# Attention heads in pairs: one QK operation for two heads, and a new order of QK, softmax and PV

## The chip, the cores and the metric

The kernel runs on the 8 cores of one Trainium2 chip. Each core works on its own pair of sequences, one of the prompt batch (4096 tokens) and one of the sample batch (8192 tokens), and the cores exchange nothing. The metric is the device time of the slowest core in microseconds (us).

## The reference

One encoder layer with two parallel attention branches, cut to what matters here:

```python
h = rmsnorm(x)
qa, ka, va, za, qb, kb, vb, zb, ga, gb = split(h @ w_in)       # 1024 -> 5376
oa = neighbourhood_attention(rms(qa), rms(ka), va, rpb) * silu(za)   # 8 heads of 64, on a grid 64 wide
ob = window_gqa_attention(rms(qb), rms(kb), vb, t5, sink) * silu(zb) # 8 heads of 64, 2 KV heads, |i-j| <= 128
y = x + (sigmoid(ga) * (oa @ w_o_a) + sigmoid(gb) * (ob @ w_o_b)) @ w_out
```

Branch A lets each query see a window of 8 rows by 16 columns of the grid; branch B sees the 128 tokens on either side. Both add a bias to the scores before the softmax.

## The kernel before, in words

The tokens are worked on in tiles of 128 (two rows of the grid): 32 tiles of the prompt sequence, then 64 of the sample sequence, 96 in all. All weights stay in SBUF as bf16; they are loaded, cast and scaled in the first 260 us.

Four generators issue the work of a tile; each yields between steps, and `run_all` (line 711) gives the steps of all four one common order. A generator of n - 1 yields has n steps, and step j stands at (j + 0.5) / n of the tile's span (0.72 of it for F and Gq). Every engine then runs its own instructions strictly in the order in which they were issued, and waits on semaphores for the others. In round t these run together:

- `At(t)` (line 604): attention of tile t, 16 heads (0 to 7 are branch A, 8 to 15 branch B), with the first heads of tile t + 1 at its end.
- `Gb(t - 1)` (line 616): the tail of the tile before. The z projections (tanh on ScalarE, the z product on VectorE, lines 622 to 635), transposes, then four times a gate projection and an o-projection (line 653) with a merge product on VectorE (line 658), the sum on GpSimd (line 662), transposes, two w_out projections (line 675) and the store.
- `Gq(t + 1)` (line 574): the q projections of the next tile, their statistics (ScalarE line 582, VectorE line 583, GpSimd) and the q transposes.
- `F(t + 4)` (line 409): the norm of a tile further on, its transposes (line 428), its v and k projections, the k statistics and the k transposes.

All projections of 8 matmuls with 512 columns are issued by `proj_chunk` (line 380), all bf16 transposes by `transposes_bf` (line 397), and their banks are emptied by `evac_T` (lines 404 and 406).

Attention of a head has three operations. `qk` (line 525) makes one matmul for each block of 128 keys, 5 blocks for an inner tile in branch A and 3 in branch B. A head has 64 channels, so the matmul reads 64 of the 128 partitions: the lower half for an even head, the upper for an odd one. `softmax` (lines 535 and 540) adds the bias table to the scores in PSUM on VectorE and takes the Exp on ScalarE, which writes pT in SBUF. `pv` (line 551) multiplies pT with the values into a part of bank 4; after every fourth head VectorE normalises the four heads and so empties this bank (lines 560 to 567).

PSUM has 8 banks. The scores have two buffers of two banks each (banks 0 and 1, banks 2 and 3); head h uses buffer h mod 2. Bank 4 takes the PV outputs, banks 5 and 6 the projections in turn, bank 7 the transposes. A bank's readers are ordered among themselves as well, so the ScalarE and the VectorE reader of one bank follow each other.

The order within `At` before the change: step j issues the softmax of head j + 1, the PV of head j, and the QK of head j + 2. Between two steps stand the projection steps of the other generators.

Of the kernel before, what the change touches and what calls it, by code (L numbers as in the profile page):

```python
# [192 lines left out]
def a_plan(i, T):  # L193
    if T < 6:
        raise ValueError("sequence too short")
    if 2 <= i <= T - 3:
        return list(range(i - 2, i + 3)), [(2, 7)]
    if i == 0:
        return [0, 1, 2, 3], [(4, 6), (7, 9)]
    if i == 1:  # L200
        return [0, 1, 2, 3], [(3, 6), (7, 8)]
    if i == T - 2:
        return list(range(T - 4, T)), [(1, 2), (3, 6)]
    return list(range(T - 4, T)), [(0, 2), (3, 5)]


def build_program(seq_tiles, dbg=None):
# [18 lines left out]
    with ExitStack() as st:  # L226
        S = Sched(nc, st)

        def sb(name, shape, dt):
            return st.enter_context(nc.sbuf_tensor("sb_" + name, shape, dt))  # L230
# [27 lines left out]
        kTa = [sb(f"kTa{i}", [128, 4, 128], BF16) for i in range(KV_R)]  # L258
        va = [sb(f"va{i}", [128, 8, 65], BF16) for i in range(KV_R)]
        kTb = [sb(f"kTb{i}", [128, 2, 128], BF16) for i in range(KV_R)]  # L260
        vb = [sb(f"vb{i}", [128, 2, 65], BF16) for i in range(KV_R)]
        kTa_r = [Res(f"kTa{i}") for i in range(KV_R)]
        va_r = [Res(f"va{i}") for i in range(KV_R)]
        kTb_r = [Res(f"kTb{i}") for i in range(KV_R)]
# [18 lines left out]
        ps = st.enter_context(nc.psum_tensor("ps", [128, 4096], F32))  # L283
        bank_r = [Res(f"bank{b}", excl=True) for b in range(8)]
        B_S, B_O, B_PJ0, B_PJ1, B_T = 0, 4, 5, 6, 7

        def bank(b, lo=0, hi=512):
            return ps[:, b * 512 + lo: b * 512 + hi]
# [28 lines left out]
        def stage_load(src_ap, n):  # L317
            k = stg_i[0] % len(stg)
            stg_i[0] += 1
            t, r, sem = stg[k]  # L320
            S.op("sp", lambda e: e.dma_start(out=t[:, 0:n], in_=src_ap), writes=[r], dma=sem)
            return t, r
# [12 lines left out]
        for c in range(8):  # L335
            for lo in range(0, D_IN, 1024):
                n = min(1024, D_IN - lo)
                t, r = stage_load(win_d[c * 128:(c + 1) * 128, lo:lo + n], n)
                cast_scaled(win[:, c, lo:lo + n], win_r, t, r, n, gcol[:, c:c + 1], [small_r])
        for c in range(4):  # L340
            t, r = stage_load(woa_d[c * 128:(c + 1) * 128, :], 1024)
            cast_scaled(woa[:, c, :], woa_r, t, r, 1024, 0.5)
            t, r = stage_load(wob_d[c * 128:(c + 1) * 128, :], 1024)
            cast_scaled(wob[:, c, :], wob_r, t, r, 1024, 0.5)
        for c in range(8):
            t, r = stage_load(wout_d[c * 128:(c + 1) * 128, :], 1024)
# [3 lines left out]
        for (dst, dst_r, bd, md, tot) in ((UAf, ua_r, uab_d, uam_d, 8 * N_UA * 128), (TBf, tb_r, tbb_d, tbm_d, 8 * 3 * 128)):  # L350
            for lo in range(0, tot, 1024):
# [3 lines left out]
                which = ("dve", "pool")[(lo // 1024) % 2]  # L355
                S.op(which, lambda e, dst=dst, lo=lo, n=n, t1_=t1_, t2_=t2_: e.tensor_tensor(
                    out=dst[:, lo:lo + n], in0=t1_[:, 0:n], in1=t2_[:, 0:n], op=ALU.add),
                    reads=[r1_, r2_], writes=[dst_r])
# [133 lines left out]
        def att_jobs(t, which):  # L492
            base, i, T = tiles[t]
            on, on_r = onorm[t % 2], onorm_r[t % 2]
            qT, qT_r = qT2[t % 2], qT2_r[t % 2]
            if which == "A":
                J, pieces = a_plan(i, T)
                tab, tab_r = UA, ua_r
            else:
                J = [j for j in (i - 1, i, i + 1) if 0 <= j < T]  # L500
                t0 = J[0] - i + 1
                pieces = [(t0, t0 + len(J))]
                tab, tab_r = TB, tb_r
            n = len(J)
            slots = [(base + j) % KV_R for j in J]
            br = 0 if which == "A" else 1

            def sinfo(k):
                sbanks = [B_S + 2 * k] + ([B_S + 2 * k + 1] if n > 4 else [])
                return sbanks, (B_S + 2 * k) * 512  # L510

            def qk(h, k):
                sbanks, soff = sinfo(k)
                half = h % 2
                qc = h // 2 if which == "A" else 4 + h // 2
                kr = [(kTa_r if which == "A" else kTb_r)[s] for s in slots]

                def fqk(e):
                    ins = None
                    for blk, s in enumerate(slots):  # L520
                        if which == "A":
                            lhs = kTa[s][half * 64:(half + 1) * 64, qc, :]
                        else:
                            lhs = kTb[s][half * 64:(half + 1) * 64, h // 4, :]
                        ins = e.matmul(ps[:, soff + blk * 128: soff + (blk + 1) * 128], lhsT=lhs,  # L525
                                       rhs=qT[half * 64:(half + 1) * 64, qc, :], start=True, stop=True)
                    return ins
                S.op("pe", fqk, reads=[*kr, qT_r[0], qT_r[1]], writes=[bank_r[b] for b in sbanks])

            def softmax(h, k):  # L530
                sbanks, soff = sinfo(k)
                col = 0
                for (a0, a1) in pieces:
                    w = (a1 - a0) * 128
                    S.op("dve", lambda e, col=col, w=w, a0=a0, a1=a1: e.tensor_tensor(  # L535
                        out=ps[:, soff + col: soff + col + w], in0=ps[:, soff + col: soff + col + w],
                        in1=tab[:, h, a0 * 128:a1 * 128], op=ALU.add),
                        reads=[bank_r[b] for b in sbanks] + [tab_r], writes=[bank_r[b] for b in sbanks])
                    col += w
                S.op("act", lambda e: e.activation(out=pT[k][:, 0:n * 128], in_=ps[:, soff: soff + n * 128], func=AF.Exp),  # L540
                     reads=[bank_r[b] for b in sbanks], writes=[pT_r[k]])

            def pv(h, k):
                vr = [(va_r if which == "A" else vb_r)[s] for s in slots]
                hh = h % 4

                def fpv(e):
                    ins = None
                    for blk, s in enumerate(slots):
                        rhs = va[s][:, h, :] if which == "A" else vb[s][:, h // 4, :]  # L550
                        ins = e.matmul(bank(B_O, hh * 65, (hh + 1) * 65), lhsT=pT[k][:, blk * 128:(blk + 1) * 128], rhs=rhs,  # L551
                                       start=(blk == 0), stop=(blk == n - 1))
                    return ins
                S.op("pe", fpv, reads=[pT_r[k], *vr], writes=[bank_r[B_O]])
                if hh == 3:
                    g = h // 4
                    ov = bank(B_O, 0, 260).rearrange("p (h d) -> p h d", d=65)
                    rd = rden[:, g * 4:(g + 1) * 4]
                    if which == "A":
                        S.op("dve", lambda e: e.reciprocal(out=rd.unsqueeze(2), in_=ov[:, :, 64:65]),  # L560
                             reads=[bank_r[B_O]], writes=[rden_r])
                    else:
                        S.op("dve", lambda e: e.tensor_tensor(out=rd.unsqueeze(2), in0=ov[:, :, 64:65],
                                                              in1=esink[:, g * 4:(g + 1) * 4].unsqueeze(2), op=ALU.add),
                             reads=[bank_r[B_O], misc_r], writes=[rden_r])
                        S.op("dve", lambda e: e.reciprocal(out=rd, in_=rd), reads=[rden_r], writes=[rden_r])
                    S.op("dve", lambda e: e.tensor_tensor(  # L567
                        out=on[:, br * 512 + g * 256: br * 512 + (g + 1) * 256].rearrange("p (h d) -> p h d", d=64),
                        in0=ov[:, :, 0:64], in1=rd.unsqueeze(2).broadcast_to([128, 4, 64]), op=ALU.mult),
                        reads=[bank_r[B_O], rden_r], writes=[on_r[br]])  # L570

            return [(lambda k, h=h: qk(h, k), lambda k, h=h: softmax(h, k), lambda k, h=h: pv(h, k)) for h in range(8)]

        def Gq(t):
            s6 = t % HT_R
# [20 lines left out]
            yield  # L596

        def at_prologue(t):
            jobs = att_jobs(t, "A")
            jobs[0][0](0)  # L600
            jobs[0][1](0)
            jobs[1][0](1)

        def At(t):
            jobs = att_jobs(t, "A") + att_jobs(t, "B")
            if t + 1 < NT:
                jobs = jobs + att_jobs(t + 1, "A")[0:2]
            for j in range(16):
                if j + 1 < len(jobs):
                    jobs[j + 1][1]((j + 1) % 2)  # L610
                jobs[j][2](j % 2)
                if j + 2 < len(jobs):
                    jobs[j + 2][0](j % 2)
                yield

        def Gb(t):
# [111 lines left out]
        for t in range(min(LEAD, NT)):  # L728
            run_all([(lambda t=t: F(t), 1.0)])
        run_all([(lambda: Gq(0), 1.0)])  # L730
        at_prologue(0)
        dbg_ev = None
        for t in range(NT + 1):
# [60 lines left out]
```

How the kernel before makes its waits and increments, by code:

```python
                def body(e, ops=ops, name=name):  # L118
                    for fn, waits, inc, standalone in ops:
                        if fn is None:
                            for k, v in waits:
                                e.wait_ge(sems[k], v)
                            continue
                        attach = None
                        ws = waits
                        if name in ("act", "dve", "pool") and waits and not standalone:
                            attach = waits[-1]
                            ws = waits[:-1]
                        for k, v in ws:
                            e.wait_ge(sems[k], v)
                        ins = fn(e)
                        if attach is not None:
                            ins._wait_ge(sems[attach[0]], attach[1])
                        ins.then_inc(sems[inc[0]], inc[1])
```

## Time and profile before

| | |
|---|---|
| median of 3 runs | 4864.36 us (4863.64 to 4867.43) |
| profiled execution, its time | 4864.09 us |
| its span (core 5, the slowest; all cores 4851.2 to 4862.6) | 4862.6 us |
| TensorE matmuls busy | 3911.6 us, 80% of the span, 27168 matmuls |
| TensorE weight loads busy | 2060.8 us |
| VectorE busy | 2257.5 us, 46% |
| ScalarE busy | 2145.8 us, 44% |
| GpSimd busy | 1231.2 us, 25% |
| mean granted TensorE clock | 0.922 of full speed |
| DMA | 198.70 MB, 41 GB/s |

The span runs from the first to the last instruction; the time of an execution has a small rest around it (1.5 us here). PE is TensorE's matmul, PEld its weight loads, which run beside matmuls, DVE is VectorE, ACT ScalarE, POOL GpSimd, SP SyncE. Matmuls are pipelined and their ends are modelled, so that the durations of matmuls in a row overlap; in the chain of waits each instruction has only the time by which it carried the chain on.

### The profile page before, as it was taken

The numbers are of one execution on the slowest core, as the hardware profiler recorded it, in microseconds if no ns is written. First come the engines' busy times: TensorE is split into PE (matmuls) and PEld (weight loads), VectorE is DVE, ScalarE is ACT, GpSimd is POOL, SyncE is SP. The second block draws the span as 40 slices with busy tenths as digits, with TensorE's granted clock in tenths as the row PEclk, the third lists the DMA queues.
The fourth block names the chain that finished last, engine by engine and source line by source line (L and its number), as shares of the span: only waits on it lengthen the run. The fifth ranks groups of instructions, "written<-read, shape, count | busy, mean of one in ns | idle before, by whom it ended". The sixth has DMA issues, their size and how long they took to land.

```text
span 4862.6 us, 72276 instructions; the slowest of 8 cores (4851.2 to 4862.6 us)
## 1 busy us (share of the span) xinstructions
PE 3911.6 (80%) x27168; PEld 2060.8 (42%) x27168; DVE 2257.5 (46%) x4320; ACT 2145.8 (44%) x3767; POOL 1231.2 (25%) x1295
## 2 busy tenths in 40 slices
PE   0278888888888888888888888888888888888887
PEld 0134444444444444444444444444444444444443
DVE  1144444444444444444444444544444444444454
ACT  1144444444444444444444444444444444444442
POOL 1222222222222222222222222222222222222221
PEclk9879999999999999999999999999999999999998
DMA  8300101010101011010101010101101010101000
GB/s 268 108 27 27 40 27 40 27 40 27 40 31 36 32 35 36 31 40 27 40 27 40 27 40 31 36 31 36 36 31 36 31 39 28 40 27 40 27 27 31
DMA packets 54624, 198.70 MB, mean 41 GB/s; under 512 B 6032, under 2 KB 7184, under 8 KB 54288
## 3 DMA queue, kind: packets, MB, share of 16 engines
q1 hardware_dynamic: 54288, 194.09, 12.0%
q8 instruction: 227, 3.72, 0.3%
q14 instruction: 109, 0.89, 0.1%
HBM read 143.74 MB, written 50.33 MB: 40 GB/s over the span
## 4 chain that ended last, share of the span: by engine, by line
PE 63%; DVE 16%; ACT 13%; issue 4%; DMA 3%; POOL 1%; ACTq 0%; SPq 0%; DVEq 0%; POOLq 0%
PE ps L380 28%; PE ps L675 11%; PE ps L653 7%; PE ps L525 7%; DVE ps L535 6%; ACT sb_pT L540 5%; PE ps L551 5%; PE ps L397 4%; DVE sb_ssq L583 2%; ACT sb_sq L582 2%; DVE sb_tmp L628 2%; DVE sb_tmp L658 2%; DVE sb_uT L406 2%; ACT sb_tmp L626 1%; PE ps L428 1%
## 5 line engine op out<-in xcount | busy, mean ns | idle before, releaser
L380 PE MATMUL ps<-sb_win,sb_hT 128*128 128x512 bf16 (+1 forms) x8448 | 1914.4, 374 | 4.2 <-DVE sb_hT L436 3.5
L540 ACT ACTIVATE sb_pT<-ps 128x384 bf16<-128x384 f32 (+3 forms) x1536 | 907.6, 591 | 1764.1 <-DVE ps L535 1162.3
L380 PEld LDWEIGHTS ps<-sb_win,sb_hT 128*128 128x128 bf16 x8448 | 781.9, 98 | 822.0 <-issue 38.0
L535 DVE TENSOR_TENSOR ps<-ps,sb_UA 128x640 f32<-128x640 f32 (+3 forms) x832 | 626.2, 763 | 9.0 <-PE ps L525 6.8
L675 PE MATMUL ps<-sb_wout,sb_uT 128*128 128x512 bf16 x1536 | 537.2, 512 | 45.9 <-DVE sb_uT L406 45.9
L551 PE MATMUL ps<-sb_vb,sb_pT 128*128 128x65 bf16 x2272 | 217.2, 208 | 390.7 <-DVE sb_onorm L567 280.5
L388 POOL TENSOR_TENSOR sb_ssq<-sb_ssq,sb_misc 128x10 f32<-128x10 f32 (+1 forms) x192 | 467.0, 2433 | 16.0
L551 PE MATMUL ps<-sb_va,sb_pT 128*128 128x65 bf16 x3776 | 239.0, 193 | 274.1 <-ACT sb_pT L540 264.9
L551 PEld LDWEIGHTS ps<-sb_vb,sb_pT 128*128 128x128 bf16 x2272 | 173.2, 109 | 616.6 <-issue 553.0
L658 DVE SCALAR_TENSOR_TENSOR sb_tmp<-sb_tmp,ps 128x512 f32<-128x512 f32 x384 | 261.3, 681 | 354.2 <-PE ps L653 354.1
L662 POOL TENSOR_TENSOR sb_ubuf<-sb_tmp 128x512 bf16<-128x512 f32 x192 | 242.8, 1265 | 680.6 <-DVE sb_tmp L658 680.6
L535 DVE TENSOR_TENSOR ps<-ps,sb_TB 128x384 f32<-128x384 f32 (+1 forms) x768 | 406.9, 553 | 4.1 <-PE ps L525 1.3
L551 PEld LDWEIGHTS ps<-sb_va,sb_pT 128*128 128x128 bf16 x3776 | 187.8, 97 | 498.2 <-issue 430.1
L628 DVE SCALAR_TENSOR_TENSOR sb_tmp<-ps,sb_stat,sb_onorm 128x512 f32<-128x512 f32 x192 | 144.1, 751 | 511.1 <-ACT sb_tmp L626 511.1
L525 PE MATMUL ps<-sb_qT,sb_kTa 64*128 64x128 bf16 x3776 | 377.6, 234 | 1.2 <-DVE sb_qT L406 1.2
L416 POOL TENSOR_SCALAR sb_stat<-sb_stat 128x1 f32<-128x1 f32 x96 | 18.3, 190 | 1368.6 <-ACT sb_sq L414 1368.6
L645 ACT ACTIVATE sb_tmp<-ps,sb_stat 128x512 f32<-128x512 f32 x384 | 263.4, 686 | 115.7 <-PE ps L551 84.6
L386 POOL TENSOR_SCALAR sb_ssq<-sb_ssq 128x10 f32<-128x10 f32 (+1 forms) x192 | 40.3, 210 | 1071.3 <-DVE sb_ssq L583 980.8
L675 PEld LDWEIGHTS ps<-sb_wout,sb_uT 128*128 128x128 bf16 x1536 | 168.8, 120 | 320.1 <-issue 254.3
L678 DVE TENSOR_TENSOR sb_xr<-ps,sb_xr 128x512 f32<-128x512 f32 x192 | 132.8, 692 | 360.1 <-PE ps L675 301.7
L428 PE MATMUL ps<-sb_small,sb_xf 128*128 128x128 f32 x768 | 129.6, 293 | 176.9 <-DMA sb_xf<-x 166.9
L525 PE MATMUL ps<-sb_qT,sb_kTb 64*128 64x128 bf16 x2272 | 268.1, 226 | 0.0
(89 smaller groups left out, 3872.0 us busy)
## 6 DMA issues: line engine op xcount, KB each, us to landing
sb_xf<-x SPq DMA_DIRECT2D x96, 512.0 KB, 3.3
sb_xr<-x SPq DMA_DIRECT2D x96, 512.0 KB, 3.3
y<-sb_xr SPq DMA_DIRECT2D x96, 512.0 KB, 2.7
sb_xf<-w_in SPq DMA_DIRECT2D x12, 512.0 KB, 6.0
sb_xr<-w_in SPq DMA_DIRECT2D x12, 512.0 KB, 5.7
sb_qf<-w_in SPq DMA_DIRECT2D x8, 512.0 KB, 7.1
sb_sq<-w_in SPq DMA_DIRECT2D x8, 512.0 KB, 6.5
sb_xf<-ua_bias SPq DMA_DIRECT2D x5, 512.0 KB, 5.7
```

The lines of the kernel that those rows point to most:

```text
L380: ins = e.matmul(bank(b, 0, n), lhsT=hT[s6][:, c, :], rhs=win[:, c, col:col + n], start=(c == 0), stop=(c == 7))
L388: S.op("pool", lambda e: e.tensor_tensor(out=ssq_ap, in0=ssq_ap, in1=cm05[:, 0:nheads], op=ALU.pow), reads=[r, misc_r], writes=[r])
L525: ins = e.matmul(ps[:, soff + blk * 128: soff + (blk + 1) * 128], lhsT=lhs, rhs=qT[half * 64:(half + 1) * 64, qc, :], start=True, stop=True)
L535: S.op("dve", lambda e, col=col, w=w, a0=a0, a1=a1: e.tensor_tensor(out=ps[:, soff + col: soff + col + w], in0=ps[:, soff + col: soff + co ...
L540: S.op("act", lambda e: e.activation(out=pT[k][:, 0:n * 128], in_=ps[:, soff: soff + n * 128], func=AF.Exp), reads=[bank_r[b] for b in sba ...
L551: ins = e.matmul(bank(B_O, hh * 65, (hh + 1) * 65), lhsT=pT[k][:, blk * 128:(blk + 1) * 128], rhs=rhs, start=(blk == 0), stop=(blk == n - 1))
L628: S.op("dve", lambda e, b=b, t1=t1, br=br: e.scalar_tensor_tensor(out=t1[:], in0=bank(b), scalar=rstd, in1=on[:, br * 512:(br + 1) * 512], ...
L645: S.op("act", lambda e, b=b, th=th: e.activation(out=th[:], in_=bank(b), func=AF.Tanh, scale=rstdh), reads=[bank_r[b], rstd_r[s6]], writes ...
L653: ins = e.matmul(bank(b2), lhsT=uT[:, br * 4 + c, :], rhs=wo[:, c, nh * 512:(nh + 1) * 512], start=(c == 0), stop=(c == 3))
L658: S.op("dve", lambda e, th=th, m1=m1, b2=b2: e.scalar_tensor_tensor(out=m1[:], in0=th[:], scalar=1.0, in1=bank(b2), op0=ALU.add, op1=ALU.m ...
L662: S.op("pool", lambda e, nh=nh: e.tensor_tensor(out=mbuf[:, nh * 512:(nh + 1) * 512], in0=tmp[1][:], in1=tmp[2][:], op=ALU.add), reads=[tm ...
L675: ins = e.matmul(bank(b), lhsT=mT[:, c, :], rhs=wout[:, c, nh * 512:(nh + 1) * 512], start=(c == 0), stop=(c == 7))
```

## The change

The function `qk_pair` issues the QK matmuls of two heads as one operation: block by block, first the even head (partitions 0 to 63, first score buffer), then the odd head (partitions 64 to 127, second score buffer). `att_jobs` returns 4 pairs for each branch in place of 8 heads. `At` has 16 yields as before: for each of 8 pairs, one step issues the softmax of both heads, and the next step issues the PV of both heads and the QK of the next pair. The prologue issues the QK of the first pair only, without its softmax.

```diff
+            def qk_pair(p):
+                qc = p if which == "A" else 4 + p
+                kr = [(kTa_r if which == "A" else kTb_r)[s] for s in slots]
+                banks = []
+                for k in range(2):
+                    banks += sinfo(k)[0]
+
+                def fqk(e):
+                    ins = None
+                    for blk, s in enumerate(slots):
+                        for half in range(2):
+                            soff = sinfo(half)[1]
+                            if which == "A":
+                                lhs = kTa[s][half * 64:(half + 1) * 64, qc, :]
+                            else:
+                                lhs = kTb[s][half * 64:(half + 1) * 64, (2 * p) // 4, :]
+                            ins = e.matmul(ps[:, soff + blk * 128: soff + (blk + 1) * 128], lhsT=lhs,
+                                           rhs=qT[half * 64:(half + 1) * 64, qc, :], start=True, stop=True)
+                    return ins
+                S.op("pe", fqk, reads=[*kr, qT_r[0], qT_r[1]], writes=[bank_r[b] for b in banks])
...
-            return [(lambda k, h=h: qk(h, k), lambda k, h=h: softmax(h, k), lambda k, h=h: pv(h, k)) for h in range(8)]
+            return [(lambda p=p: qk_pair(p),
+                     lambda p=p: (softmax(2 * p, 0), softmax(2 * p + 1, 1)),
+                     lambda p=p: (pv(2 * p, 0), pv(2 * p + 1, 1))) for p in range(4)]
...
         def at_prologue(t):
-            jobs = att_jobs(t, "A")
-            jobs[0][0](0)
-            jobs[0][1](0)
-            jobs[1][0](1)
+            att_jobs(t, "A")[0][0]()
 
         def At(t):
             jobs = att_jobs(t, "A") + att_jobs(t, "B")
             if t + 1 < NT:
-                jobs = jobs + att_jobs(t + 1, "A")[0:2]
-            for j in range(16):
-                if j + 1 < len(jobs):
-                    jobs[j + 1][1]((j + 1) % 2)
-                jobs[j][2](j % 2)
-                if j + 2 < len(jobs):
-                    jobs[j + 2][0](j % 2)
+                jobs = jobs + att_jobs(t + 1, "A")[0:1]
+            for p in range(8):
+                jobs[p][1]()
+                yield
+                jobs[p][2]()
+                if p + 1 < len(jobs):
+                    jobs[p + 1][0]()
                 yield
```

## Rows read from the trace of the kernel before

**Rows 1.** Busy time by stretch, sum of ten tiles: us, then PE, PEld, DVE, ACT, POOL.

```profile
sum 482.00, PE 407.51 PEld 216.61 DVE 232.89 ACT 224.00 POOL 127.21; mean PE 40.75 PEld 21.66 DVE 23.29 ACT 22.40 POOL 12.72
```

**Rows 2.** What the PV matmuls of line 551 waited for: us, times.

```profile
  ACT sb_pT L540: 374.9, 393
  DVE sb_onorm L567: 280.5, 184
```

**Rows 3.** Chain of waits after the z_a projection: start us, us, what.

```profile
2030.41 0.70 ACT sb_tmp L626
...
2031.21 0.75 DVE sb_tmp L628
2031.96 0.75 DVE ps L535
...
2032.80 0.71 ACT sb_pT L540
...
2033.64 0.31 PE ps L551 x5
2033.95 0.38 PE ps L525 x5
```

**Rows 4.** Chain of waits, from the k projection to the second o-projection.

```profile
2048.14 1.86 PE ps L380 x8
2049.99 0.86 PE ps L653 x4
...
2053.52 0.27 PE ps L525 x3
2053.80 0.98 PE ps L653 x4
```

**Rows 5.** Timeline of TensorE's weight loads, a QK of branch B: start, us, count last.

```profile
2005.53 0.17 PEld L525 LDWEIGHTS ps<-sb_qT,sb_kTb 64*128 64x128 bf16 x3
```

**Rows 6.** Groups of instructions, shapes apart: count, busy us, mean ns, idle before.

```profile
L535 DVE TENSOR_TENSOR ps<-ps,sb_UA 128x640 f32<-128x640 f32 x704 | 572.1, 824 | 0.0
L540 ACT ACTIVATE sb_pT<-ps 128x640 bf16<-128x640 f32 x704 | 496.2, 705 | 1017.2 <-DVE ps L535 465.6 <-DVE sb_rden L563 369.9 <-DVE sb_rden L560 167.5
L535 DVE TENSOR_TENSOR ps<-ps,sb_TB 128x384 f32<-128x384 f32 x736 | 393.9, 558 | 2.7
L540 ACT ACTIVATE sb_pT<-ps 128x384 bf16<-128x384 f32 x736 | 360.9, 491 | 634.5 <-DVE ps L535 632.1
L658 DVE SCALAR_TENSOR_TENSOR sb_tmp<-sb_tmp,ps 128x512 f32<-128x512 f32 x384 | 261.3, 681 | 354.2 <-PE ps L653 354.1
L525 PEld LDWEIGHTS ps<-sb_qT,sb_kTb 64*128 64x128 bf16 x2272 | 129.9, 96 | 42.8
```

**Rows 7.** Timeline of TensorE, waits in branch B: start, us, in brackets the wait.

```profile
2056.17 0.25 PE L551 MATMUL ps<-sb_vb,sb_pT 128*128 128x65 bf16 x3 [1.40 <-DVE sb_onorm L567]
...
2065.91 0.25 PE L551 MATMUL ps<-sb_vb,sb_pT 128*128 128x65 bf16 x3 [1.63 <-DVE sb_onorm L567]
...
2067.56 0.25 PE L551 MATMUL ps<-sb_vb,sb_pT 128*128 128x65 bf16 x3 [1.13 <-ACT sb_pT L540]
...
2070.42 3.57 PE L675 MATMUL ps<-sb_wout,sb_uT 128*128 128x512 bf16 x8 [0.43 <-DVE sb_uT L406]
```

**Rows 8.** Chain of waits at the tile's end, behind the first w_out projection.

```profile
2073.99 0.17 PE ps L551 x3
2074.16 0.63 PE ps L525 x5
2074.79 1.83 PE ps L675 x8
```

**Rows 9.** Busy time by microsecond: PE, PEld, DVE, ACT, POOL, granted clock, DMA.

```profile
2007.00:2008.00 1.00, 0.00 (x0) 0.00 (x0) 0.96 (x4) 0.49 (x1) 0.83 (x2) 1.00 0.00 0
...
2019.00:2020.00 1.00, 0.36 (x6) 0.32 (x6) 0.37 (x1) 0.97 (x2) 0.84 (x1) 1.00 0.00 0
...
2023.00:2024.00 1.00, 1.00 (x3) 0.30 (x2) 0.00 (x0) 0.27 (x1) 0.00 (x0) 0.50 0.00 0
```

## Prediction

> **What bounds the kernel now.** I read the stretches by tile first. Ten consecutive tiles of 128 tokens take 482.00 us, 48.2 each, and TensorE counts as busy for 40.75 of them [rows 1]; the other engines lie far below that. So TensorE sets the pace, and the gain or loss of this change is what it does to TensorE's busy time and to the 7.4 us per tile in which it waits. Next I read what ends these waits before the PV matmuls (line 551): the Exp that makes pT (374.9 us in all) and the normalisation that empties the PV bank (280.5 us) [rows 2]. Together that is 6.8 us per tile over 96 tiles: the waits of TensorE are nearly all in attention. Last I followed the chain of waits through one tile, to see what one such wait is made of. After the z_a projection ends (2030.39) come tanh, the z product on VectorE, the bias add of one head, its Exp, and at 2033.64 the PV of that head, 0.31, then the QK of another, 0.38 [rows 3]. Between tanh and PV TensorE had 1.85 us of projection and an earlier head's PV and QK to do, and then nothing.
>
> **What the change does to the order.** The step counts stay 16 yields, so each attention step keeps its place among the projection steps. Before, step j held the softmax of head j+1, the PV of head j and the QK of head j+2: TensorE got 16 small portions, each head's QK, softmax and PV one step apart. After, an even step holds the softmax of two heads and nothing for TensorE, an odd step holds two PVs and the QK of the next two heads. No instruction is added or dropped on any engine: 64 QK matmuls per inner tile, 64 PV matmuls, 16 adds, 16 Exps. What is gone is 8 of 16 QK operations with their semaphore, and no DMA moves. What is moved past the pair is every projection's evacuation: it stands behind two adds on VectorE and two Exps on ScalarE instead of one.
>
> **Price of the pair on TensorE.** Five QK matmuls of one head take 0.38 in the chain [rows 3] and three take 0.27 [rows 4]. The difference, 0.055 per matmul, leaves 0.105 per operation that does not depend on its size. The new order alternates partitions 0 to 63 and 64 to 127 and writes two different pairs of banks, so two matmuls might run side by side. The trace shows no such pair, so I bound it. Below: no gain, two heads at 0.76 and 0.54. Above: the pair takes as long as one head now, which saves 0.38 on each of 4 pairs of branch A and 0.27 on each of 4 of B, 2.6 us per tile. In between lies the rate at which weights come in. The nearest row is the QK's own: three loads take 0.17, and one lasts 0.096, so they start some 0.038 apart [rows 5, 6]. At that rate a pair is 0.105 + 10 x 0.038 = 0.485 and 0.105 + 6 x 0.038 = 0.333, a saving of 0.275 and 0.207, four times each: **1.9 us per tile**. It lies on the path, since TensorE comes out of each wait with exactly this work.
>
> **Price of the new waits**, stage by stage, with QK at its old price.
> - Pair 0 (after z_a). The chain of rows 3 is the same up to the first head's PV at 2033.64. The second head's add runs beside the first Exp, and its own Exp ends 0.70 later [rows 6], so its PV starts at 2034.34. Then 0.31 and two QKs, 0.76: TensorE moves on at 2035.41 against 2034.33 now. That is one Exp and one QK more, 0.70 + 0.38 = **+1.08**; before, the other head's PV and QK lay ahead of the wait and filled it. Behind the waiting PV on TensorE stand the other PV, the next QKs and then the x transposes and projections, for which ScalarE and VectorE wait in turn, so all of it is late by this.
> - Pair 1 (after z_b) and pair 2 (behind the q statistics) have the same shape: VectorE reaches the add at the same time as now, the first PV comes where it now comes, the second 0.70 later. **+1.08 each.**
> - Pair 3. Now there is no wait: the k projection starts at 2048.14, and the next o-projection at 2053.80, 5.66 later [rows 4]. After: k projection 1.86, first o-projection 0.86, then the merge product on VectorE (0.68), the add, the Exp: by rows 3 the product's start to PV is 2.43 with a 0.75 product, so 2.36, and the first PV starts at 5.1 and the second at 5.8. With 0.31 and 0.54 for two QKs of branch B that is 6.65: **+1.0**.
> - Pair 4. The wait of 1.40 on the normalisation [rows 7] goes, since that is now queued ahead of the adds and a whole step earlier. What is late next is merge product 0.68, two adds of 0.56 and an Exp of 0.49 behind the normalisation, against o-projection and gate projection as cover, some 2.8 us. I make it 0.4 left, then 0.3 for the second Exp: **-0.6**; the bounds are -1.4 (all gone) and 0.
> - Pair 5. No wait on Exp; but the k transposes stand directly behind the q transposes' evacuation, with no PV and QK between: **+0.25** (bounds 0 and 0.4).
> - Pair 6. Now two waits, 1.63 and 1.13, with PV and QK between [rows 7]. After: nothing is left for TensorE between the last o-projection and PV 12, so the two heads wait in one piece, 2.9, and 0.3 for the second: **+0.1**.
> - Pair 7. Now PV 14 and QK 16 run while TensorE would wait for the merged tile's evacuation, of which 0.43 is left before the first w_out projection [rows 7]. After, both stand behind that projection, and this stretch runs at half clock (below): a PV 0.17 and a QK 0.63 [rows 8], less what the clock has risen by then, **+0.7**.
> The sum is 1.08 x 3 + 1.0 - 0.6 + 0.25 + 0.1 + 0.7 = 4.7, rounded down to 4.6 for the overlaps of 0.02 to 0.08 between neighbours on one engine. Less 1.9: **+2.7 us per tile**. With 95 tiles (the first has no tail of a tile before it) that is +256. The profiled execution took 4864.1 (span 4862.6 and 1.5 around it), the median of the runs is 4864.4; so **5120**. The loading of weights in the first 260 us is untouched.
>
> The Trainium skill has a rule on the pair (page "TensorE: Matmul & The Clock Gate", Part 3: Packing small matmuls): matmuls in different row groups run at the same time, their starts some 4 ns apart. By that the saving would be the upper bound, and the time that of the second case below. No run here shows it yet.
>
> **The clock.** In each tile the granted clock is 1.00 through the two waits of pair 6 and then 0.50, the lower level of 1.2 GHz, while the first w_out projection runs [rows 9]. Its eight matmuls take 3.57, the second projection's 1.83 [rows 7, 8]; with transposes, PV and QK the stretch costs about 2.4 us per tile. TensorE had been nearly idle before the fall. The new order idles more in this place, so the fall stays in my sum.
>
> **The cases.**
> 1. As above: 5120, by the bounds on pair 4 from 5045 to 5180. For it: every stall is the present chain plus one Exp. Chance 0.44.
> 2. Full overlap: the pair costs what one head costs now. 4.6 - 2.6 = 2.0, x 95 = 190: 5054. For it: different banks and partitions; against it: loads at their present rate bring a pair of branch A to 0.485. Chance 0.16.
> 3. The pair does not overlap (the change is no pairing on the array): saves between nothing and the 0.105 of 8 operations, 0.8. 3.8 to 4.6 x 95: 5225 to 5301. Chance 0.14.
> 4. A second fall of the clock in each tile, at the waits of pairs 0 to 3, which become 1.4 to 1.6 and 0.4 with one PV between. Against: the present 1.40 at pair 4 brings none, a whole microsecond at busy 0.00 passes at 1.00 [rows 9]. Price as for the first, 2.4 x 95 = 228: 5348. Chance 0.12.
> 5. Faster: the clock no longer falls at the tile's end, because TensorE's work is bunched there in fewer, longer pieces and the w_out projections follow after the PVs. 4.6 - 2.4 = 2.2 is then to be paid by the pair: with more than 2.2 saved the kernel gains, with 2.6 it is -0.4 x 95, 4826; with 1.9 it is 4893. Against: the wait ahead becomes longer. Chance 0.11, of which 0.03 within the band of no change.
> 6. Alternating halves costs the 0.105 at every matmul: (10 - 2) x 0.105 x 4 + (6 - 2) x 0.105 x 4 = 5.0 more than now, 9.6 x 95: about 5780. Against: weights come in without a gap at present. Chance 0.03.
>
> **Range and chances.** Half of the bound on pair 4 below case 2 gives 5010; up to 5360 takes in cases 3 and most of 4. Left out are 5, 6 and the upper part of 4, about 0.19. A measurement tells 0.2% (10 us) from no change: faster 0.08, same 0.03, slower 0.89.
>
> **What would show it.** Right: per tile about 51 us, TensorE busy 39 to 40; PV of a pair's first head waits 1 to 1.6 on Exp and the second 0.4 again, in pairs 0 to 3; waits on the normalisation nearly gone; one wait near 2.9 ahead of PV 12; ten QK matmuls in about 0.5. Wrong: if pairs 0 to 3 wait no longer than now, the order is not what I read; if the clock stays at 1.00 through w_out, case 5; if it falls twice per tile, case 4; if ten QK matmuls take 0.76, case 3, if 0.38, case 2.

## The result, and the profile after

The changed kernel takes 5260.49 us (median of 9 runs; 4864.32 for the kernel before, 10 runs): a ratio of 1.0817, 95% interval 1.0805 to 1.0829. It is **slower** by 8.2%, 396 us; 5120 was forecast, with a range of 5010 to 5360. In some executions of every kernel here the cores of one die show a lower granted clock and more time; times below are of executions without that, and since the profiled execution of the changed kernel had it on one die, its rows are those of core 3 on the other (span 5261.0).

Busy time by stretch, core 3 of the changed kernel, columns as in [rows 1]: two tiles, of which the first has one stretch of low clock and the second three.

```profile
2120.32:2171.48 51.16, 38.30 (x287) 19.27 (x286) 23.30 (x44) 22.44 (x39) 12.45 (x13) 0.93 0.10 32
2222.66:2277.40 54.74, 41.95 (x287) 20.97 (x286) 23.22 (x45) 22.55 (x39) 12.44 (x13) 0.84 0.09 30
```

The first tile answers to [rows 1]: TensorE is busy for 38.30 us where it was 40.75, so the change saves 2.45 on it, and yet the tile takes 51.16 where it took 48.2, so the waits went from 7.4 to 12.9. VectorE and ScalarE do what they did. The second tile does the same work with TensorE busy for 41.95, at a mean granted clock of 0.84.

What the PV matmuls waited for, as in [rows 2], same core:

```profile
  ACT sb_pT L561: 1041.9, 1044
  DVE ps L556: 19.7, 9
```

The waits on the normalisation (280.5 us before) are gone, those on the Exp went from 374.9 to 1041.9.

The timeline of TensorE through one tile of the changed kernel (start us, us, group; the wait before it in brackets). Line 572 is PV, 546 QK, 695 the w_out projections. Pair p holds the heads 2p and 2p + 1, so that PV 0 and 1 belong to pair 0, PV 4 and 5 to pair 2, PV 12 and 13 to pair 6.

```profile
2119.42 3.62 PE L380 MATMUL ps<-sb_win,sb_hT 128*128 128x512 bf16 x16
2124.58 0.31 PE L572 MATMUL ps<-sb_va,sb_pT 128*128 128x65 bf16 x5 [1.54 <-ACT sb_pT L561]
2125.32 0.31 PE L572 MATMUL ps<-sb_va,sb_pT 128*128 128x65 bf16 x5 [0.42 <-ACT sb_pT L561]
2125.56 0.45 PE L546 MATMUL ps<-sb_qT,sb_kTa 64*128 64x128 bf16 x10
2125.94 0.66 PE L428 MATMUL ps<-sb_small,sb_xf 128*128 128x128 f32 x4
...
2131.65 0.31 PE L572 MATMUL ps<-sb_va,sb_pT 128*128 128x65 bf16 x5 [1.16 <-ACT sb_pT L561]
...
2133.01 1.90 PE L380 MATMUL ps<-sb_win,sb_hT 128*128 128x512 bf16 x8
...
2140.02 0.31 PE L572 MATMUL ps<-sb_va,sb_pT 128*128 128x65 bf16 x5 [2.06 <-ACT sb_pT L561]
...
2141.30 1.89 PE L380 MATMUL ps<-sb_win,sb_hT 128*128 128x512 bf16 x8
...
2146.40 0.31 PE L572 MATMUL ps<-sb_va,sb_pT 128*128 128x65 bf16 x5 [0.46 <-ACT sb_pT L561]
...
2147.65 1.04 PE L673 MATMUL ps<-sb_wob,sb_uT 128*128 128x512 bf16 x4
...
2151.34 0.61 PE L572 MATMUL ps<-sb_vb,sb_pT 128*128 128x65 bf16 x6 [0.92 <-ACT sb_pT L561]
...
2152.15 0.62 PE L397 MATMUL ps<-sb_identb,sb_nrm 128*128 128x128 bf16 x8
...
2156.90 1.04 PE L673 MATMUL ps<-sb_wob,sb_uT 128*128 128x512 bf16 x4
2161.08 0.60 PE L572 MATMUL ps<-sb_vb,sb_pT 128*128 128x65 bf16 x6 [3.14 <-ACT sb_pT L561]
...
2161.89 0.62 PE L397 MATMUL ps<-sb_identb,sb_ubuf 128*128 128x128 bf16 x8
2163.75 3.57 PE L695 MATMUL ps<-sb_wout,sb_uT 128*128 128x512 bf16 x8 [1.24 <-DVE sb_uT L406]
...
2168.23 2.52 PE L695 MATMUL ps<-sb_wout,sb_uT 128*128 128x512 bf16 x8
2170.59 3.62 PE L380 MATMUL ps<-sb_win,sb_hT 128*128 128x512 bf16 x16
```

Read it from the waits: 1.54 and 0.42 ahead of PV 0 and 1, the same shape ahead of pairs 1, 2 and 3, then 3.14 ahead of PV 12 in place of the 1.63 and 1.13 of [rows 7], and 1.24 where 0.43 was left ahead of w_out. Then read the QK: ten matmuls begin at 2125.56 and the next group begins 0.38 later, which is what five took in [rows 3].

The same starts cut the tile into the eight stages of the prediction (before: 2028.48, 2034.27, 2040.55, 2048.11, 2053.73, 2058.82, 2063.24, 2068.15, 2076.45 in its timeline of TensorE):

| stage up to the end of | before | after | difference | predicted, with the pair's 1.9 shared out |
|---|---|---|---|---|
| pair 0 | 5.79 | 6.52 | +0.73 | +0.80 |
| pair 1 | 6.28 | 7.07 | +0.79 | +0.80 |
| pair 2 | 7.56 | 8.29 | +0.73 | +0.80 |
| pair 3 | 5.62 | 6.35 | +0.73 | +0.80 |
| pair 4 | 5.09 | 4.50 | -0.59 | -0.80 |
| pair 5 | 4.42 | 4.75 | +0.33 | +0.05 |
| pair 6 | 4.91 | 4.99 | +0.08 | -0.10 |
| pair 7, w_out | 8.30 | 8.70 | +0.40 | +0.42 |
| tile | 47.97 | 51.17 | **+3.20** | +2.77 |

Over 94 tiles that is 301 us of the 396. The rest is in tiles like the second of the stretches above. In the clock record of core 0, of 90 inner tiles 54 have one fall of the granted clock (51.17 us on average), 20 have two (52.83) and 16 three (54.60), a mean of 52.15; before, 85 of 90 have one (47.83), a mean of 47.95. So 0.98 us per tile, 92 us, come from further falls: 16 of these at the waits of pair 0, 36 at those of pair 2. Where they strike is seen in the timeline of the second tile:

```profile
2228.03 0.71 PE L546 MATMUL ps<-sb_qT,sb_kTa 64*128 64x128 bf16 x10
2228.67 1.12 PE L428 MATMUL ps<-sb_small,sb_xf 128*128 128x128 f32 x4
2229.58 4.30 PE L380 MATMUL ps<-sb_win,sb_hT 128*128 128x512 bf16 x16
...
2245.38 3.19 PE L380 MATMUL ps<-sb_win,sb_hT 128*128 128x512 bf16 x8
```

The groups behind the waits of pair 0 and of pair 2 run long: QK 0.71 for 0.45, sixteen projection matmuls 4.30 for 3.62, eight 3.19 for 1.89. In the stretch 2246 to 2247, columns as in [rows 9], the granted clock is 0.50, the 1.2 GHz level:

```profile
2246.00:2247.00 1.00, 1.00 (x3) 0.30 (x2) 0.00 (x0) 0.00 (x0) 1.00 (x1) 0.50 0.00 0
```

### The profile page after: what moved, and what is told of

It is laid out like the page before. It is cut to its first block, busy times and chain, and to the rows that moved or that the text cites. A ratio compares the mean times of both kernels' runs of the same rounds, so it can differ in the third digit from the quotient of the medians.

```text
span 5332.0 us, 72391 instructions; the slowest of 8 cores (5250.8 to 5332.0 us)
## 1 busy us (share of the span) xinstructions
PE 3957.7 (74%) x27168; PEld 1943.6 (36%) x27168; DVE 2253.9 (42%) x4320; ACT 2165.8 (41%) x3767; POOL 1230.7 (23%) x1295
## 4 chain that ended last, share of the span: by engine, by line
PE 42%; DVE 22%; ACT 20%; POOL 9%; issue 5%; DMA 2%; ACTq 0%; POOLq 0%; DVEq 0%; SPq 0%
PE ps L380 17%; PE ps L695 11%; ACT sb_pT L561 10%; DVE ps L556 9%; PE ps L546 4%; DVE sb_tmp L678 4%; PE ps L572 4%; POOL sb_ssq L388 3%; PE ps L673 3%; DVE sb_tmp L648 2%; DVE sb_ssq L606 2%; ACT sb_tmp L646 2%; POOL sb_ubuf L682 2%; POOL sb_nrmk L463 2%; ACT sb_sq L605 2%
## 5 line engine op out<-in xcount | busy, mean ns | idle before, releaser
L380 PE MATMUL ps<-sb_win,sb_hT 128*128 128x512 bf16 (+1 forms) x8448 | 2071.7, 399 | 4.2 <-DVE sb_hT L436 3.5
L380 PEld LDWEIGHTS ps<-sb_win,sb_hT 128*128 128x128 bf16 x8448 | 847.3, 104 | 989.1 <-issue 446.5
L695 PE MATMUL ps<-sb_wout,sb_uT 128*128 128x512 bf16 x1536 | 570.0, 538 | 118.8 <-DVE sb_uT L406 118.8
L556 DVE TENSOR_TENSOR ps<-ps,sb_UA 128x640 f32<-128x640 f32 (+3 forms) x832 | 599.2, 763 | 7.2 <-PE ps L546 5.0
L572 PE MATMUL ps<-sb_vb,sb_pT 128*128 128x65 bf16 x2272 | 195.4, 210 | 387.0 <-ACT sb_pT L561 371.1
L646 ACT ACTIVATE sb_tmp<-ps,sb_stat 128x512 f32<-128x512 f32 x192 | 131.9, 687 | 848.7 <-PE ps L380 847.0
L572 PEld LDWEIGHTS ps<-sb_va,sb_pT 128*128 128x128 bf16 x3776 | 170.3, 98 | 813.9 <-issue 813.9
L556 DVE TENSOR_TENSOR ps<-ps,sb_TB 128x384 f32<-128x384 f32 (+1 forms) x768 | 388.5, 552 | 1.3 <-PE ps L546 1.3
L572 PEld LDWEIGHTS ps<-sb_vb,sb_pT 128*128 128x128 bf16 x2272 | 142.5, 108 | 585.6 <-issue 583.9
L665 ACT ACTIVATE sb_tmp<-ps,sb_stat 128x512 f32<-128x512 f32 x384 | 261.9, 682 | 10.1 <-PE ps L380 7.8
L606 DVE TENSOR_REDUCE sb_ssq<-sb_sq 128x16 f32<-128x1024 f32 x96 | 117.1, 1220 | 320.9 <-ACT sb_sq L605 320.9
```

The costliest lines, as they stand in the source:

```text
L380: ins = e.matmul(bank(b, 0, n), lhsT=hT[s6][:, c, :], rhs=win[:, c, col:col + n], start=(c == 0), stop=(c == 7))
L606: S.op("dve", lambda e: e.tensor_reduce(out=ssq[:, 0:16], in_=sq[:].rearrange("p (h d) -> p h d", d=64), axis=AX.X, op=ALU.add), reads=[sq ...
L646: S.op("act", lambda e, b=b, th=th: e.activation(out=th[:], in_=bank(b), func=AF.Tanh, scale=rstdh), reads=[bank_r[b], rstd_r[s6]], writes ...
L665: S.op("act", lambda e, b=b, th=th: e.activation(out=th[:], in_=bank(b), func=AF.Tanh, scale=rstdh), reads=[bank_r[b], rstd_r[s6]], writes ...
L695: ins = e.matmul(bank(b), lhsT=mT[:, c, :], rhs=wout[:, c, nh * 512:(nh + 1) * 512], start=(c == 0), stop=(c == 7))
```

## The experiments

All times are the shortest of a run's executions (run 5's stands on one execution, run 6's on two); the changed kernel's shortest is 5258.8, that of the kernel before 4860.5. "Unread matmuls" multiply the identity with the weights into the transposes' bank, and nobody reads the product; the output stays the same.

**1. The two QKs of a pair as two operations.**

```diff
-            return [(lambda p=p: qk_pair(p),
+            return [(lambda p=p: (qk(2 * p, 0), qk(2 * p + 1, 1)),
```

> The new order of steps, but the two QKs of a pair as two operations, one after the other on the same half, as before the change; nothing else differs. Theory A (the pairing itself gains: ten matmuls of a pair take 0.39 us in the chain where one head's five took 0.38, so up to 2.6 us per tile, and the loss is all from the order): slower than the changed kernel by 1.6 to 2.6 us per tile, 5410 to 5510 us. Theory B (alternating the halves of the array gains nothing, or it is the alternation that costs): 5260 us or less.

Measured: 5343.6, below what theory A had said and above B. The timeline of TensorE (core 0) shows why:

```profile
2106.61 0.52 PE L525 MATMUL ps<-sb_qT,sb_kTa 64*128 64x128 bf16 x10
2107.06 0.66 PE L428 MATMUL ps<-sb_small,sb_xf 128*128 128x128 f32 x4
```

Five matmuls of the lower half and then five of the upper half take 0.45 from start to start, against 0.38 interleaved in the changed kernel, and against twice 0.38 when other work stands between them. So two heads' QKs run side by side even as two operations. In the trace the second operation starts at 2106.684, before the third matmul of the first (2106.731), so that TensorE does not start these matmuls strictly in the order of issue. Interleaving them is worth 0.07 per pair in branch A and 0.01 in B. The other 70 us are mostly clock again: on core 0 this kernel has 190 falls in 90 tiles, the changed kernel 142. Run 9 takes them out.

**2. Softmax of the pair directly behind its QK.**

```diff
-                jobs[p][1]()
-                yield
                 jobs[p][2]()
                 if p + 1 < len(jobs):
                     jobs[p + 1][0]()
+                    jobs[p + 1][1]()
+                yield
                 yield
```

> The changed kernel with one thing moved: the softmax of a pair is issued directly behind its QK, in the same step, and the step after that is empty. Theory A (the loss is the order: the adds stand behind a whole slot of projection evacuations, and TensorE has only one slot of projections as cover): the waits before PV, 12.4 us per tile, mostly go, and with them the falls of the clock; 38 to 42 us per tile, 3950 to 4400 us. Theory C (VectorE and ScalarE are what is late: the evacuations then stand behind the adds and Exps, and the waits move to the projections' banks): 5000 us or more.

Measured: 5029.7. Theory A is wrong by a wide margin, the time is in the range of theory C. The waits before PV nearly went, but others came; timeline of TensorE, core 0:

```profile
2109.16 1.89 PE L380 MATMUL ps<-sb_win,sb_hT 128*128 128x512 bf16 x8 [1.92 <-DVE sb_hT L436]
...
2117.50 1.89 PE L380 MATMUL ps<-sb_win,sb_hT 128*128 128x512 bf16 x8 [2.61 <-ACT sb_vb L448]
...
2138.09 1.01 PE L397 MATMUL ps<-sb_identb,sb_ubuf 128*128 128x128 bf16 x8 [4.18 <-POOL sb_ubuf L684]
```

By the chain of waits, the first of these stands behind two adds on VectorE (1.47 us) and the second behind two Exps on ScalarE (1.41). The third waits for the merged tile, whose last product comes behind an Exp pair and the evacuation of the k transposes. A pair of branch A is a lump of 1.65 us on VectorE and 1.41 on ScalarE [rows 6]; in both places that were tried, what is behind it is late.

**3. The same move in the kernel before.**

```diff
-                if j + 1 < len(jobs):
-                    jobs[j + 1][1]((j + 1) % 2)
                 jobs[j][2](j % 2)
                 if j + 2 < len(jobs):
                     jobs[j + 2][0](j % 2)
+                    jobs[j + 2][1](j % 2)
```

> The kernel before the change with that one move: the softmax of head j + 2 directly behind its QK, single heads, no pairs. Theory A: its waits before PV, 6.8 us per tile, and its fall of the clock, 2.4, mostly go: 40 to 43 us per tile, 4100 to 4400 us, and slower than the paired form of the same order by at most 2.6 us per tile, 245 us. Theory C: within 2% of 4864 us.

Measured: 4827.9, ratio 0.9889 (0.979 to 0.9989). Theory C. With single heads, the same order is 200 us faster than with pairs, although TensorE has more to do, at nearly the same mean clock (0.903, and 0.896 to 0.906): what the lumps of two cost is more than what back-to-back QKs save.

**4. Unread matmuls in the waits of pairs 0 and 2.**

```diff
                 yield
+                if p in FILL:                  # {0: 6, 2: 7}
+                    fill(FILL[p])
                 jobs[p][2]()
```

> The changed kernel with matmuls that nobody reads put into TensorE's waits ahead of PV 0 (six of 512 columns, 1.36 us, where 1.54 are waited) and ahead of PV 4 (seven, 1.58 us, where 2.06 are waited); the bank of the transposes takes them. Theory A (the second and third fall of the clock in 40 of 90 tiles come from these waits): those falls go, every inner tile takes 51.15 to 51.4 us in place of 52.15 on average, 5150 to 5190 us. Rival (the falls have another cause, or the filler is late and costs its own time): 5260 us or more.

Measured: 5163.7, in the range of theory A: 95 us less than the changed kernel, against the 92 worked out from the clock record. All 90 inner tiles of core 0 have one fall, and they take 51.16 us.

**5. A third filler, ahead of PV 12** (`{0: 6, 2: 7, 6: 11}`).

> As the filler run before it, with eleven more unread matmuls (2.5 us) ahead of PV 12, where 3.14 are waited. Theory A (the fall of the clock at the tile's end comes from this wait and costs what the w_out projections lose at half clock, 3.57 and 2.5 against 1.83 each, with PV and QK about 2.6 us): no fall in inner tiles, 48.5 us per tile, 4890 to 4940 us against 5164 with the first two fillers. Rival (the clock falls all the same, in the 1.24 us ahead of w_out): 5160 us or more.

Measured: 4953.0, 13 us above theory A's range, at a mean granted clock of 0.980. On core 0 the fall at the tile's end is gone from all but one of the 90 inner tiles, but 29 have a fall behind the waits of pair 1, which have no filler:

```profile
2120.43 0.31 PE L572 MATMUL ps<-sb_va,sb_pT 128*128 128x65 bf16 x5 [1.16 <-ACT sb_pT L561]
...
2122.01 3.00 PE L380 MATMUL ps<-sb_win,sb_hT 128*128 128x512 bf16 x7 [0.16 <-issue]
```

The 60 tiles without a fall take 48.44, the 30 with one 49.83. So the regular fall costs 51.16 - 48.44 = 2.72 per tile, and the 211 us between runs 4 and 5 are that, less what the new falls cost.

**6. Unread matmuls in the kernel before** (`if j in FILL: fill(FILL[j])` with `{12: 6, 13: 4}`, ahead of PV j).

> The kernel before the change with unread matmuls in its two waits of the tile's end: six ahead of PV 12 (1.36 us in a wait of 1.63) and four ahead of PV 13 (0.9 in 1.13). Theory A (its one fall of the clock per tile comes from these waits and costs 2.4 us): no fall in inner tiles, 45.5 us per tile, 4620 to 4670 us. Rival (the clock falls all the same): 4860 us or more.

Measured: 4657.4, as theory A said, 4.2% faster than the kernel before and the fastest of all kernels here. Its timeline, core 0:

```profile
2122.75 1.46 PE L608 MATMUL ps<-sb_win,sb_identb 128*128 128x512 bf16 x6 [0.17 <-DVE sb_kTb L487]
2124.21 0.25 PE L551 MATMUL ps<-sb_vb,sb_pT 128*128 128x65 bf16 x3
...
2124.67 1.04 PE L608 MATMUL ps<-sb_win,sb_identb 128*128 128x512 bf16 x4
2125.86 0.25 PE L551 MATMUL ps<-sb_vb,sb_pT 128*128 128x65 bf16 x3 [0.16 <-ACT sb_pT L540]
...
2128.39 1.67 PE L687 MATMUL ps<-sb_wout,sb_uT 128*128 128x512 bf16 x7 [0.98 <-DVE sb_uT L406]
```

The fillers stand where TensorE waited anyway, and w_out runs at 1.67 for the seven matmuls that the trace shows, where eight took 3.57 [rows 7]. On core 0 the fall at the tile's end is gone here too; 70 of 90 inner tiles have none and take 45.40, against 47.83 with the regular fall, so this fall costs 2.43. The other 20 have one behind the wait of 1.40 at pair 4. Tiles without a fall of the clock in pairs (run 5) against single heads (this run) are 48.44 - 45.40 = 3.04 apart: nearly all of the stage table's 3.20, with no clock in it.

**7. The two softmaxes of a pair apart.** The first head's directly behind the QK, the second's where it was.

```diff
-                jobs[p][1]()
+                jobs[p][1](1)
                 yield
                 jobs[p][2]()
                 if p + 1 < len(jobs):
                     jobs[p + 1][0]()
+                    jobs[p + 1][1](0)
```

> The changed kernel with the two softmaxes of a pair apart: that of the first head directly behind the pair's QK, that of the second where it was, a step later; PVs and QKs as in the changed kernel. Theory A (pairs 0 to 3 each lose one Exp, 0.70 us, because both heads' softmaxes stand in the same place and the second PV waits for both): the waits before PV of pairs 0 to 3 shrink by about 0.7 each, 48 to 49 us per tile, 4960 to 5080 us with some second falls of the clock. Rival (what costs is that a whole slot holds no attention work for TensorE, whatever the softmaxes do): 5200 us or more.

Measured: 4851.2, ratio to the kernel before 0.9975 (0.9934 to 1.0017): the loss of the change is gone. Timeline of TensorE, core 0, pairs 0 and 2:

```profile
2118.78 0.32 PE L572 MATMUL ps<-sb_va,sb_pT 128*128 128x65 bf16 x5
2120.49 0.31 PE L572 MATMUL ps<-sb_va,sb_pT 128*128 128x65 bf16 x5 [1.39 <-ACT sb_pT L561]
...
2132.18 0.31 PE L572 MATMUL ps<-sb_va,sb_pT 128*128 128x65 bf16 x5
2134.29 0.31 PE L572 MATMUL ps<-sb_va,sb_pT 128*128 128x65 bf16 x5 [1.80 <-ACT sb_pT L561]
```

The first head waits no more, and the second waits 1.39 and 1.80 where both together waited 1.96 and 2.37: 0.57 less, near the 0.70 of one Exp. All four pairs of branch A save 0.57 to 0.62 of their waits. In the stages the loss is gone in full: by the starts of this timeline pairs 0 to 2 take 5.78, 6.28 and 7.56, as before the change. Tiles with one fall take 47.79, a little below theory A's 48 to 49, and the further falls of the clock went as well (91 falls in 90 tiles), which theory A had not counted on.

**8. PV and QK in turn**, so that QKs stand apart.

```diff
-                jobs[p][2]()
-                if p + 1 < len(jobs):
-                    jobs[p + 1][0]()
+                for k in range(2):
+                    jobs[p][2](k)
+                    if p + 1 < len(jobs):
+                        jobs[p + 1][0](k)
```

> The changed kernel with PV and QK in turn: PV of the first head, QK of the next pair's first head, PV of the second head, QK of the next pair's second head. Theory A' (what the change saves on TensorE comes from two QKs standing back to back, since they cost 0.45 together even unpaired and 0.38 each alone; in pairs 0 to 3 the QK can stand inside the wait of 0.42 for the second Exp): those pairs cost the same, the others 0.25 more each, 5260 to 5360 us. Rival (the saving is lost in full, 2.6 us per tile): 5450 to 5510 us.

Measured: 5531.8, outside both. In the timeline the stages of pairs 0 to 3 cost what they cost in the changed kernel (PV 0 to the next group 1.36 in both), but core 0 has 260 falls of the clock in 90 tiles, so the run did not tell the theories apart. Hence the next two, with the fillers of run 4.

**9. Run 1 with the fillers.**

> The filler run with unread matmuls ahead of PV 0 and PV 4, which takes 51.16 us per tile with one fall of the clock in each, and its two QKs of a pair again as two operations, each on its own half. So the price of the interleaving stands free of the second falls. Theory A' (two QKs back to back already run side by side on the two halves; the timeline shows 0.45 against 0.38 us for a pair of branch A and 0.28 against 0.27 in B): 0.3 to 0.4 us per tile, 5185 to 5215 us against 5164. Rival (the interleaving is worth the 2.6 us per tile of two full operations): 5380 us or more.

Measured: 5175.3, 12 us above run 4, even less than theory A' had said. This settles it: the one operation for two heads is worth 0.13 us per tile.

**10. Run 8 with the fillers.**

> PV and QK in turn, as in the alternating run, with the unread matmuls ahead of PV 0 and PV 4, so that the price of two QKs standing apart shows without second falls of the clock. Theory A' (by the timeline of the alternating run the stages of pairs 0 to 3 cost the same, those of pairs 4 to 6 some 0.1 more each, that of pair 7, at half clock, 0.76 more): 1.0 to 1.2 us per tile, 5255 to 5285 us against 5164. Rival (apart costs the 2.6 us per tile that 16 operations of 0.38 and 0.27 cost more than 8): 5400 us or more.

Measured: 5337.5, between the two. On core 1, tiles with one fall take 51.59 on average, 0.4 above run 4, but 43 of 90 tiles have a second one all the same. So without further falls QKs apart cost 0.4 per tile in this order, where the second QK stands inside a wait; most of the rest of the difference is clock.

**11. Softmaxes apart (run 7), with eight unread matmuls ahead of PV 12.**

> The kernel with the two softmaxes of a pair apart (47.8 us per tile, one fall of the clock), and eight unread matmuls, 1.8 us, ahead of PV 12, where it waits 2.09. Theory A: the fall goes, 45.4 us per tile, 4620 to 4680 us. Rival (the 0.70 and 1.37 that are still waited there are enough for the fall): 4850 us or more.

Measured: 4770.8, ratio 0.9821 (0.9779 to 0.9863), between the two. The clock still falls in 69 of 90 tiles of core 0, for a shorter time (mean granted clock 0.964 after 0.922). Waits of 0.70 ahead of PV 13 and 1.78 ahead of w_out are left; no run takes them out, so that they bring the fall is not shown.

**12. Softmaxes apart, with the steps of F spread** (span 1.57 for 0.72), a k projection in the place of the filler.

> The kernel with the softmaxes apart, and the steps of the k and v projections spread over the whole tile and beyond (span 1.57 in place of 0.72), so that a k projection of 1.85 us stands between the last o-projection and PV 12: useful work in place of a filler. Theory A: the wait of 2.09 mostly goes and the fall of the clock with it, 44.5 to 46.5 us per tile, 4540 to 4720 us. Rival (the work is missing where it was taken away, and the waits and the fall move to pairs 2 and 3): 4820 us or more.

Measured: 4790.2, ratio 0.9872 (0.9835 to 0.9908): between the two, and by the trace the rival. The wait of 2.09 ahead of PV 12 is gone, but pair 2, which has lost its cover, waits:

```profile
2148.44 0.44 PE L572 MATMUL ps<-sb_va,sb_pT 128*128 128x65 bf16 x5 [3.64 <-ACT sb_pT L561]
2148.81 0.71 PE L546 MATMUL ps<-sb_qT,sb_kTa 64*128 64x128 bf16 x10
```

## Why the prediction was right in its direction, and where it was short

- **The direction and its main terms held.** Pairs 0 to 3 were to lose one Exp and one QK each, less what the pair saves; they lost 0.73 to 0.79 where 0.80 was forecast. With the real saving added back (0.38 in pairs 0 to 2, 0.27 in pair 3) the new waits cost 1.11, 1.17, 1.11 and 1.00, where 1.08 and 1.0 stood in the sum. Run 7 shows the reason as given: with one softmax of each pair moved ahead, 0.57 to 0.62 of these waits go, and so does the loss.
- **The pair's price on TensorE was mis-sized, and its reason was wrong.** "Price of the pair" took 1.9 us per tile from the rate of weight loads; case 2 (all of the second head's QK free, 2.6) came true: 0.38 for ten matmuls. The Trainium skill's rule in "TensorE: Matmul & The Clock Gate", Part 3: Packing small matmuls, which had given that case, agrees with this row and with the starts in the trace (2125.561 and 2125.564 for the first two matmuls). The loads do not set the rate: those of three matmuls took 0.17 before [rows 5], those of six take 0.17 in the changed kernel, core 3:

```profile
2147.37 0.17 PEld L546 LDWEIGHTS ps<-sb_qT,sb_kTb 64*128 64x128 bf16 x6
```

But it is not the new operation that gains it: runs 1 and 9 have it without any interleaving, for 0.13 us per tile more. What gains is that two QKs on opposite halves follow each other.
- **"It lies on the path" failed for pairs 4 to 6.** There the table shows 0.2 to 0.3 less than forecast in each, 0.21 + 0.28 + 0.18 = 0.67 us per tile, though the QK was cheaper still; the cheaper QKs of pairs 0 to 3 gave back 0.22. The chain of waits shows why. In the kernel before, it runs through TensorE's projections here (core 5):

```profile
2056.69 1.83 PE ps L380 x8
...
2059.43 0.86 PE ps L653 x4
...
2061.22 1.73 PE ps L380 x8
```

In the changed kernel (core 3) it leaves TensorE behind the o-projection that ends at 2148.70 and comes back only with PV 12:

```profile
2147.72 0.98 PE ps L673 x4
...
2149.22 1.97 POOL sb_ssq L388
...
2151.32 1.04 POOL sb_nrmk L463
...
2152.84 1.23 POOL sb_ubuf L682
...
2154.09 0.69 DVE sb_tmp L678
...
2161.08 0.25 PE ps L572 x3
```

In between stand the k statistics and the merged sum on GpSimd, then a merge product, adds, Exps, the k evacuations and the normalisation. TensorE waited 0.92 ahead of pair 4, where 0.4 was forecast, 0.37 and 0.18 in pair 5, where 0.25 was, and 3.14 ahead of PV 12, where 2.9 was. What its QKs saved here became waiting. (The terms that the prediction gives for pair 4, -1.40 + 0.4 + 0.3, make -0.7 and not its -0.6.)
- **Case 4 was right in part, and had been left out of the sum.** Further falls of the clock came behind the waits of pairs 0 and 2, in 36 of 90 tiles of core 0 (39 of core 3) and not in all; they cost 92 to 95 us, by the clock record and by run 4, some 1.7 each where 2.4 was priced. The argument against it, that the 1.40 at pair 4 brings no fall before, does not hold: in the kernel before, 5 of 90 inner tiles of core 0 have a second fall right behind it. One of them, where eight matmuls take 3.55 in place of 1.90:

```profile
2578.47 0.25 PE L551 MATMUL ps<-sb_vb,sb_pT 128*128 128x65 bf16 x3 [1.40 <-DVE sb_onorm L567]
2578.66 0.34 PE L525 MATMUL ps<-sb_qT,sb_kTb 64*128 64x128 bf16 x3
2578.93 3.55 PE L380 MATMUL ps<-sb_win,sb_hT 128*128 128x512 bf16 x8
```

- **The fall at the tile's end stayed in the sum and nearly cancelled**, as forecast: priced at 2.4 per tile, it costs 2.43 in the kernel before (run 6) and 2.72 in the changed one (run 5).
- Together: +256 forecast, 301 for the order and 92 for the clock found. The order alone would give some 5165, inside the bounds of the prediction's own sum (5045 to 5180). That 5260 lies in the range is owed to its upper part, opened for cases 3 and 4: the further falls of case 4 came, at 92 us where it gave 228.

What stays open: why with the same waits, 1.54 and 0.42 or 1.40, the clock falls in one tile and not in the next; the rows show no difference ahead of it. Open too is why PV and QK in turn bring 260 falls (run 8). And a version in which useful work fills the waits was tried once (run 12) and not found.

## What to carry to other kernels

When engines work in order, doubling the piece that is passed between them (two adds and two Exps at a time) lengthens each wait by one more step of the chain, and the engine that was to gain waits it out. Before pricing an overlap, price the lump: count what stands behind it on each queue, and ask whether the work that had filled the wait is still issued ahead of it. A saving counts only in stretches where the chain of waits runs through the engine that saves. And read the granted clock in the stretch behind every wait of the matmul engine, since a wait can cost again in what runs after it.

## What the hardware did that was not expected

- Five QK matmuls on one half of the partitions cost 0.38 us between other work, and five more on the other half only 0.07 more when issued behind them as a separate operation, 0.00 when interleaved (0.38, 0.45 and 0.38 for the whole). The working in the prediction from three and five matmuls (0.055 each and 0.105 fixed) says nothing about the two halves.
- Work that nobody reads made both kernels faster: ten unread matmuls per tile took 203 us off the kernel before, 24 took 306 off the changed one (5258.8 to 4953.0).
